# A transformer step on eight cores: five weight conversions moved into the feed-forward, fronts of neighbour tiles one group earlier, reciprocals of eight attention blocks on VectorE

### Which function is being tuned?

```python
def _layer(x, mod, ...):
    shift1, scale1, gate1 = mod[:, None, 0], mod[:, None, 1], mod[:, None, 2]
    shift2, scale2, gate2 = mod[:, None, 3], mod[:, None, 4], mod[:, None, 5]
    u = (_layer_norm(x) * (1.0 + scale1) + shift1).astype(dt)
    proj = jnp.einsum('btd,de->bte', u, w_in)
    q_raw, k_raw, v_raw, p = jnp.split(proj, [...], axis=-1)
    q, k = _rms_norm(q_raw, q_gain), _rms_norm(k_raw, k_gain)   # then rotary on latent tokens
    attn = _block_attention(q, keys, vals)                      # softmax(q k^T / sqrt(128)) v
    pool = _pool_mixer(p, w_pool, pool_scale)
    mix = jnp.einsum('bte,ed->btd', jnp.concatenate([attn, pool], axis=-1), w_out)
    x1 = (_layer_norm(DEEPNORM_ALPHA * x + gate1 * mix) * ln1_g + ln1_b).astype(dt)
    u2 = (_layer_norm(x1) * (1.0 + scale2) + shift2).astype(dt)
    h = jnp.square(jax.nn.relu(jnp.einsum('btd,df->btf', u2, w_ff1)))
    f = jnp.einsum('btf,fd->btd', h, w_ff2)
    return (_layer_norm(DEEPNORM_ALPHA * x1 + gate2 * f) * ln2_g + ln2_b).astype(dt), k, v
```

### What does the change do?

Three edits. The front of a neighbour tile stands six groups ahead of its first group instead of five (F_ST moves with it). For blocks 0 to 7 of attention the reciprocal of the sums is one operation on VectorE instead of a logarithm and an exponential on ScalarE; blocks 8 to 19 stay on ScalarE. Of the 22 conversions in attention 17 stay, and five are issued in the first chunk of the feed-forward, each after eight more 128-column pieces of the first product.

```diff
 for _i, _t in enumerate(SEQ):
-    _s = FIRST_G[_i] - (4 if is_own(_t) else 5)
+    _s = FIRST_G[_i] - (4 if is_own(_t) else 6)
     if _i >= 1:
         _s = max(_s, F_AT[-1] + 1)
     F_AT.append(_s)
     F_ST.append(max(_s - (4 if is_own(_t) else 3), F_ST[-1] + 1))
...
+ACT_REC0 = 8
...
                 for u, kind, a in TASKS[b]:
-                    if kind == "sel" and c == u + 2:
+                    if kind == "sel" and c == u + 2 and a[0] >= ACT_REC0:
                         act_reciprocal(e, a[0], a[1], 7)
...
         def dve_normalise(e, b, hd, bank):
             k = 2 * b + hd
-            e.wait_ge(s_re, k + 1)
+            if b >= ACT_REC0:
+                e.wait_ge(s_re, k + 1 - 2 * ACT_REC0)
+            else:
+                e.wait_ge(s_sb, k + 1)
+                if k >= 1:
+                    e.wait_ge(s_nm, k)
+                else:
+                    for i in range(4):
+                        e.wait_ge(d_qs[i], 16 * 10)
+                e.reciprocal(out=rcp, in_=PSB[bank]).then_inc(s_rs, 1)
+                e.wait_ge(s_rs, k + 1)
             e.wait_ge(s_pve, k + 1)
...
+            k = N_CONV1
             for z in range(11):
                 for y in range(2):
-                    e.wait_ge(s_S, U_BEG[JOB_B0 + z] + (4, 22)[y])
-                    load_conv(e, N_CONV1 + 2 * z + y)
+                    if y == 0 or z % 2 == 0:
+                        e.wait_ge(s_S, U_BEG[JOB_B0 + z] + (4, 22)[y])
+                        load_conv(e, k)
+                        k += 1
                     if z < 8:
                         load_mod(e, 16 + 2 * z + y)
...
             e.dma_start(out=tab_b, in_=ln2_b.to_broadcast([128, D])).then_inc(d_t2, 16)
+            for k in range(27, 32):
+                e.wait_ge(s_f1, 8 * (k - 27) + 1)
+                load_conv(e, k)
             for m in range(5):
```

### Where does the old version spend its time?

One profiled execution on the slowest core, in us unless ns is written; L12 is line 12 of the kernel. 1 busy time (PEld: TensorE's weight loads), 2 busy tenths in 40 slices (PEclk: granted clock), 3 DMA queues, 4 the chain that ended last, 5 costly groups with the idle time before them and its releaser, 6 DMA issues.

```text
span 4079.0 us, 54242 instructions; the slowest of 8 cores (4050.6 to 4079.0 us)
## 1 busy us (share of the span) xinstructions
PE 3781.1 (93%) x19261; PEld 1680.6 (41%) x19261; DVE 1247.5 (31%) x2320; ACT 1491.4 (37%) x2671; POOL 257.3 (6%) x275
## 2 busy tenths in 40 slices
PE   2599999999969999899999999999999999999998
PEld 1244444333323333344444444444444444444443
DVE  2237775111222332571222221223221322223113
ACT  1257776888757777431110121102110221012101
POOL 0001010100000000370000000000000000000000
PEclk8799999999989999999999999999999999999999
DMA  9927996986998999537554565557555665456553
GB/s 182 172 87 148 160 165 116 170 137 107 128 130 141 160 141 153 194 140 268 154 177 146 174 227 165 165 146 226 175 175 150 180 218 177 153 171 224 152 151 129
DMA packets 227693, 666.26 MB, mean 163 GB/s; under 512 B 53176, under 2 KB 149912, under 8 KB 168168
## 3 DMA queue, kind: packets, MB, share of 16 engines
q1 hardware_dynamic: 120184, 463.40, 37.4%
q0 software_dynamic: 107248, 199.40, 31.0%
HBM read 741.49 MB, written 125.89 MB: 213 GB/s over the span
## 4 chain that ended last, share of the span: by engine, by line
PE 77%; DMA 6%; ACT 5%; DVE 5%; issue 3%; another core or an unknown queue 2%; POOL 1%; DVEq 0%; SPq 0%; ACTq 0%; POOLq 0%
PE ps L752 27%; PE ps L769 26%; PE ps L614 6%; PE ps L630 5%; PE ps L663 4%; PE ps L535 3%; PE ps L638 2%; DMA big<-w_mod 2%; ACT big L984 2%; DVE big L1061 1%; ACT big L817 1%; PE ps L530 1%; DMA x1s<-big 1%; PE ps L793 1%
## 5 line engine op out<-in xcount | busy, mean ns | idle before, releaser
L752 PE MATMUL ps<-big 128*128 128x512 bf16 x5120 | 1108.8, 380 | 6.7 <-DMA big<-wsc 6.7
L769 PE MATMUL ps<-big 128*128 128x512 bf16 x4864 | 1053.2, 379 | 9.6 <-DVE big L1436 9.6
L752 PEld LDWEIGHTS ps<-big 128*128 128x128 bf16 x5120 | 501.6, 98 | 613.1 <-issue 10.8
L769 PEld LDWEIGHTS ps<-big 128*128 128x128 bf16 x4864 | 474.9, 98 | 580.8 <-issue 11.9
L984 ACT ACTIVATE big<-ps,big 128x1024 bf16<-128x1024 f32 x584 | 631.0, 1113 | 187.4 <-PE ps L614 184.4
L1025 ACT ACTIVATE big<-ps 128x512 f32<-128x512 f32 x320 | 191.1, 597 | 1174.5 <-PE ps L752 1171.6
L1436 DVE TENSOR_TENSOR big<-big 128x512 bf16<-128x512 f32 x320 | 220.7, 692 | 811.4 <-ACT big L1025 811.4
L614 PE MATMUL ps<-big 128*128 128x512 bf16 x1168 | 351.6, 383 | 34.2 <-ACT big L984 33.0
L535 PE MATMUL ps<-big 128*128 128x512 bf16 x1600 | 364.8, 383 | 1.4 <-issue 1.4
L630 PE MATMUL ps<-big 128*128 128x512 bf16 x1168 | 349.2, 381 | 7.1 <-ACT big L963 6.6
L663 PE MATMUL ps<-big 128*128 128x512 bf16 x1280 | 314.1, 386 | 11.0 <-DMA big<-mixs 11.0
(11 more groups left out here) (135 smaller groups left out, 2203.2 us busy)
## 6 DMA issues: line engine op xcount, KB each, us to landing
big<-wsc SPq DMA_DIRECT2D x320, 1024.0 KB, 6.2
wsc<-w_ff POOLq DMA_DIRECT2D x32, 2048.0 KB, 40.5
big<-xs SPq DMA_DIRECT2D x48, 1024.0 KB, 12.0
big<-x1s POOLq DMA_DIRECT2D x36, 1024.0 KB, 13.7
big<-w_mod POOLq DMA_DIRECT2D x32, 1024.0 KB, 28.0
x1s<-big SPq DMA_DIRECT2D x20, 1024.0 KB, 6.0
big<-w_mod POOLq DMA_DIRECT2D x8, 2048.0 KB, 22.9
ys<-big POOLq DMA_DIRECT2D x16, 1024.0 KB, 6.9
```

What stands on the lines that cost most here:

```text
L752: m = e.matmul(PSB[j], lhsT=half_v[i % 5][:, kc, j * 128:(j + 1) * 128], rhs=uT2[:, 8 * h + kc, :], start=(h == 0 and kc == 0), stop=(h == ...
L769: m = e.matmul(PSB[4 + t], lhsT=hT[:, q * 8 + kc, t * 128:(t + 1) * 128], rhs=half_v[i % 5][:, kc, :], start=(q == 0 and kc == 0), stop=(q ...
```

### How long did it take before?

| | |
|---|---|
| time, median of 3 runs | 4064.26 us (4064.24 to 4085.75) |
| the profiled execution | 4080.51 us; span 4079.0 us on core 4, the slowest of 8 (4050.6 on core 5) |
| busy share of the span | TensorE 93%, ScalarE 37%, VectorE 31%, GpSimd 6% |
| front end after the startup, 255 to 715 us | TensorE busy 427.8 of 460 us, ScalarE 319.2, VectorE 310.2 |
| attention, first part, 715 to 1150 us | TensorE busy 409.1 of 435 us, ScalarE 362.8, VectorE 75.8 |
| conversions | 32 of 2048 KB written each, median 40.5 us from issue to landing |
| reciprocal on ScalarE | two operations of 128x512, 0.60 and 0.63 us |

### Faster or slower?

New time over old: 1.0105, so slower.

The changed kernel took 4115.27 us (median of 5, lowest 4108.21) against 4064.26 us before: 1.0105 times the time, 95% interval 1.0068 to 1.0142. It is slower by about 1%.

A forecast was written before the change was run, and what follows sets the result against it. TensorE was taken to bound the kernel, with only its waits within reach. Front end -3, reciprocals -7, late attention -13, feed-forward entry -3 and collisions +2 made -24, about 4040 us, range 4014 to 4063.

The forecast's parts named there:

- the front end: Waits for the scaled row of a tile's front, 40.3 us on the slowest core: 3 us off, between 15 off and 12 on.
- most of the wait stays: Neighbour tiles' fronts: statistics can overtake only one 1.5 us unit end on VectorE, and the consumer moves a whole group too.
- Reciprocals, 7 us off: Early attention: sixteen reciprocals leave ScalarE, each with TensorE standing 0.46 us behind it; VectorE's form free up to about 3 us.
- Conversions, 16 us off: Five conversions leave late attention and its DMA queue: 13 us off there, 3 us more at the entry to the feed-forward.
- late attention: DMA 97% busy, TensorE waits 35.4 us, twice, for modulation weights; moving five conversions away takes 13 us off.
- the entry to the feed-forward: Where attention hands over to the feed-forward: moving the five conversions takes 3 us more off.
- Feed-forward, 2 us on: First products, DMA 63% busy in 224 us, leave 83 us of engine time for five conversions; 2 us added for collisions.
- the strongest one for a slower kernel: Feed-forward: last conversion lands after products gating the second feed-forward, front end gains nothing; 35 us waits, 4085 us; slower 0.07.

### Why was the prediction wrong?

**The main cause.** The change made the kernel slower because TensorE's transposes of the neighbour tiles moved a whole projection group earlier while the scaled rows that they read moved by less. The stretch from the first latent projection to the first scores went from 441 to 500 us. With the neighbour fronts put back and the other two edits kept, it took 439 us and the kernel 0.991 (0.988 to 0.995) of the time before.

**The step that failed.** The prediction gave the front end 3 us off, between 15 off and 12 on, and it was 59 on. It had both terms in hand: one unit end of 1.5 us was all that the statistics could overtake on VectorE, and their consumer on TensorE moved by a whole group, whose length, 3.6 us, it did not put down. It then said that "most of the wait stays" instead of subtracting: a row that comes 1.5 us sooner for a consumer that comes 3.6 us sooner is 2 us later, at each of some 15 pairs of tiles. That alone is about 30 us on, outside the bound that was given; in the traces TensorE stood still 2.4 us more at a pair, and 31 us more over the stretch (62.6 against 31.6 us, mean of the cores).

**The second half of the 59 us: the clock.** A pair of tiles, one own and one neighbour, took 30.6 us instead of 25.9. TensorE stood 1.77 and 2.20 us where it had stood once for 1.61, which is 2.4 us more. Behind the two stops, with 0.38 us of work between them, the next 16 transposes took 1.86 us instead of 1.06 and the next group ran about 1.1 us longer: 1.9 us more. On the slowest core it is so at all pairs but the first (1.54 us). Over the whole stretch the same matmuls took 436.5 us instead of 408.6, so 28 of the 59 us are the slower clock, and 31 the stops themselves. The mean granted clock between 500 and 600 us fell from 1.00 to 0.89 of full speed, a mixture of its two levels, 2.4 and 1.2 GHz. The prediction priced a stop as its own length. The Trainium skill ("TensorE: Matmul & The Clock Gate", Part 1: The HAM clock gate) says that TensorE's default is the throttled clock and that activity releases it; the trace agrees: behind the stops the transposes took 1.86 us against 1.06, and one group later the groups took 3.62 us again.

**What made the first of the two stops.** ScalarE works in order. Its root for the neighbour tile moved one slot earlier and stood 5.15 us for VectorE's statistics, with the copy of another tile's keys behind it, and TensorE's next transposes needed the bank that this copy empties. That wait makes 26.5 us in all, where the kernel before had one of 1.7 us. It is not what lost the time by itself: with the transposes put back and the statistics left early it stayed at 26.5 us, while the stretch took 443 us, 2 more than before, since the wait for the scaled row was gone. With the transposes left six groups ahead and the statistics yet one slot earlier the stretch took 422 us, 19 less than before the change. So the position six groups ahead is sound; the row was not early enough for it.

**Reciprocals, 7 us off.** Right. Attention took 886.3 us with them on VectorE for eight blocks and 894.4 with all on ScalarE, 8 us. The prediction took the 0.46 us that TensorE stands behind a reciprocal on ScalarE sixteen times; the waits for exponentials were 28.8 us (mean of the cores) with all of them on ScalarE and about 20 with sixteen on VectorE. It let VectorE's form cost up to about 3 us for nothing, and it took 3.36; TensorE waited for it 4 times, 1.7 us in all. The Trainium skill ("VectorE: DVE Perf Modes", Walkthrough: the 8-slice pipeline in each mode) says that a reciprocal there is an iterative divide with a repeat count of 8; the trace shows that it is slow, 3357 ns for 128x512 from PSUM where a multiplication of that size took 690, and does not show by what steps.

**Conversions, 16 us off.** The mechanism was right, the size was not. The prediction took 13 us in late attention and 3 at the entry to the feed-forward; the conversions alone took 31 us off attention (925.7 to 894.4) and nothing off the tail. It counted only TensorE's direct waits for modulation weights, and took the quietest core to have none. In fact every core had some, 8.1 us on the quietest and 35.4 on the slowest, 18 on the mean, and with the conversions moved they are gone. Two more gains were left out. The waits for exponentials fell from 36.0 to 28.8 us (the longest single one from 10.9 to 0.8), and the matmuls of attention took 6 us less, with the granted clock between 1150 and 1600 us at 1.00 where it had been 0.95 to 0.98. The three make the 31 us. In the late part DMA was busy without a break before (a share of 0.99 to 1.03 by core) and 0.77 to 0.85 after; with that every core came to 894 or 895 us, where before they had spread from 915 to 940. By which path the late transfers held up the exponentials was not tested.

**Feed-forward, 2 us on.** It was 9 us in the changed kernel and 13 with the neighbour fronts put back. The prediction priced the engine time, and the 83 us of it that it counted as idle were there: the DMA share went from 0.63 to 0.95 of 224 us, about 72 us more. But what counts is when the last conversion lands: it was issued at 1964 us with others still in flight, the wait for it ended 106 us later, beside half slabs in SyncE's queue, and the half slab that waits for all conversions came 11.6 us too late for TensorE. The prediction named this way to lose, with a front end that gains nothing, as the strongest one for a slower kernel; it did not have the front end itself losing. Its price does not add up either: 35 us of new waits for 20 saved, on 4064, is 4079 us and not the 4085 that it gave.

**Sum.** The front end's +59 and the feed-forward's +9 stand against attention's -39, with 4 us of small differences: +33 us on the mean core. The prediction had -3 and +2 against -23.

### What carries over to other kernels?

When a schedule moves a consumer and its producer by the same number of slots, work out for each how much time that is in its own engine's order: a slot of TensorE is a whole group, a slot of an in-order VectorE or ScalarE only the work that is overtaken, and the difference, times the number of tiles, is the price. In this kernel two stops of some 2 us close together cost TensorE nearly as much again in the clock (28 us beside 31), so a wait that repeats in each tile can be dearer than its length. Idle DMA time is not enough for a transfer that something waits for: what counts is the landing of the last one against the load that is gated by it.

### What was not expected of the hardware?

Two stops of TensorE of 1.77 and 2.20 us, 0.38 us apart, were enough for the next matmuls to run at the lower clock, while the single stop of 1.61 us in the kernel before was mostly followed by transposes of 1.05 us at the full clock (of six between 400 and 560 us, one was followed by slower ones of 1.63). Length may count too: the first pair of the kernel before has a single stop of 2.2 us, and on six of the eight cores slower transposes followed it (1.60 to 1.83 us), on the other two transposes of 1.05. No run separates the length of a stop from how close the one before it was.

A conversion lands in 28.7 us on the median of all 32 in the changed kernel, and the five in the feed-forward took 94 to 120 us each. They overlapped with each other and with the half slabs, 208 us from the first issue to the last landing; how much of it is due to either was not tested.
